# One attention program with eight gate rows beside it, and half of the decay masks on POOL

## The edit

The attention's states, outputs and norm become one program, `stage_third_gla`, that goes head by head and does the last eight of the sixteen gate rows between its steps. Those eight rows leave the jobs of the stages before (`jobs` is 56 long in place of 64; the slices stay at 24, 34 and the end), so each later row moves eight places forward, and the weight stream is laid out in the new order. The norm multiplies the output by its gain and by r straight out of PSUM, and the reciprocal root of all four heads is taken in one tile. The tiles of the attention and of the state-space stage share memory, and the first loads of the state-space stage are issued inside the attention's program (`SsmLoads`). In the state-space stage the backward direction's masks are multiplied by POOL, the forward direction's by VectorE as before. The functions `stage_gla_states` and `stage_gla_out` are gone.

```diff
+def stage_third_gla(nc, core, feed, h, ps, jobs, tiles, merged, ssm):
+    v_tok, b, attn = tiles
+    q, k = merged[:, 0:4], merged[:, 4:8]
+    k_tok = merged[:].rearrange("p (h d) (c n) -> p h d c n", h=4, c=4)
+    with ExitStack() as ctx:
+        s = core.scope(nc, ctx, "mix")
+        rows_ = Rows(nc, core, s, feed, h, ps[:, 0:2], jobs)
+        kd, edge = s.sb("kd", [P, 4, 2, T]), s.sb("edge", [P, 2, 4, 4])
+        states = s.sb("states", [P, 2, 2, 4, 256])
+        sq, mean = s.sb("sq", [P, 2, T]), s.sb("mean", [P, T])
+        many = len(jobs)
...
+        def now(d, i):
+            return 3 - i if d else i
+        with nc.Block() as block:
+            @block.sync
+            def _(sp):
+                def load_start(hd):
+                    if hd >= 2:
+                        sp.wait_ge(mixed, 2 * (hd - 1))
+                    for d in range(2):
+                        sp.dma_start(states[:, hd % 2, d, now(d, 0)], dram["start"][4 * d + hd]
+                                     ).then_inc(start_in[hd % 2], 16)
+                for hd in range(2):
+                    load_start(hd)
+                ssm.load_x(sp, 0, 0)
+                ssm.load_x(sp, 0, 1)
+                ssm.load_b(sp, 0)
+                rows_.sync(sp, 2)
+                for hd in range(4):
+                    sp.wait_ge(turned, 2 * hd + 2)
+                    sp.dma_start(kd[:, hd], rows(dram["z"][Z3["r"] + 2 * hd * P:Z3["r"] + 2 * (hd + 1) * P])
+                                 ).then_inc(r_in[hd], 16)
+                    rows_.sync(sp, 3 + hd)
+                    if hd < 2:
+                        load_start(hd + 2)
+                rows_.sync(sp, many - 1)
+                sp.wait_ge(mixed, 8)
+                ssm.load_c(sp, 0)
+                ssm.load_cum(sp, 0, 0)
+                ssm.load_cum(sp, 0, 1)
+                rows_.sync(sp, many + 1)
+                ssm.load_cum(sp, 0, 2)
+                ssm.load_cum(sp, 0, 3)
+                ssm.load_start(sp, 0)
+                ssm.load_e(sp, 0, 0)
+                rows_.all_stored(sp)
+            @block.gpsimd
+            def _(pool):
+                feed.split_lo(pool, feed.index(*jobs[-1][:2]) + feed.cut)
+            @block.tensor
+            def _(pe):
+                def turn(hd, d):
+                    n = 2 * hd + d
+                    pe.wait_ge(weighted, d + 1)
+                    if n:
+                        pe.wait_ge(copied, n)
+                    for c in range(4):
+                        at = slice(c * P, (c + 1) * P)
+                        last = nc.tensor.transpose(ps[:, 2, at], kd[:, hd, d, at], core.ident[:])
+                    last.then_inc(turned, 1)
+                def products(hd):
+                    pe.wait_ge(copied, 2 * hd + 2)
+                    for m in range(6):
+                        n, i, d = 6 * hd + m, m // 2, m % 2
+                        if n >= 2:
+                            pe.wait_ge(advanced, n - 1)
+                        nc.tensor.matmul(ps[:, 6 + d, :256], k_tok[:, hd, d, now(d, i)],
+                                         v_tok[:, now(d, i), hd * 256:(hd + 1) * 256], start=True, stop=True
+                                         ).then_inc(product_, 1)
+                def mix(hd):
+                    pe.wait_ge(advanced, 6 * hd + 6)
+                    pe.wait_ge(scaled, 2)
+                    for e in range(2):
+                        n = 2 * hd + e
+                        if n >= 2:
+                            pe.wait_ge(gained, n - 1)
+                        to = slice(hd * 256 + e * P, hd * 256 + (e + 1) * P)
+                        for c in range(4):
+                            at = slice(c * P, (c + 1) * P)
+                            nc.tensor.matmul(ps[:, 4 + e, at], v_tok[:, c, to], attn[:, hd, c], start=True, stop=False)
+                            for d in range(2):
+                                last = nc.tensor.matmul(ps[:, 4 + e, at], states[:, hd % 2, d, c, e * P:(e + 1) * P],
+                                                        b[:, d, hd, at], start=False, stop=d == 1)
+                        last.then_inc(mixed, 1)
+                def sums(hd):
+                    for e in range(2):
+                        pe.wait_ge(squared, 2 * hd + e + 1)
+                        last = nc.tensor.matmul(ps[32 * hd:32 * hd + 32, 3], core.ones[:, 48:80], sq[:, e],
+                                                start=e == 0, stop=e == 1)
+                    last.then_inc(summed, 1)
+                rows_.tensor(pe, 2)
+                turn(0, 0)
+                turn(0, 1)
+                for hd in range(4):
+                    products(hd)
+                    if hd < 3:
+                        turn(hd + 1, 0)
+                    rows_.tensor(pe, 3 + hd)
+                    if hd < 3:
+                        turn(hd + 1, 1)
+                    if hd:
+                        sums(hd - 1)
+                    mix(hd)
+                rows_.tensor(pe, many - 1)
+                sums(3)
+                rows_.tensor(pe, many)
+                pe.wait_ge(rooted, 1)
+                pe.wait_ge(advanced, 24)
+                pe.wait_ge(gained, 8)
+                for hd in range(4):
+                    nc.tensor.matmul(ps[:, 4 + hd], core.pick[:, hd], mean[:], start=True, stop=True).then_inc(wide, 1)
+            @block.scalar
+            def _(act):
+                a = nc.scalar
+                def square(hd):
+                    for e in range(2):
+                        n = 2 * hd + e
+                        act.wait_ge(mixed, n + 1)
+                        if hd:
+                            act.wait_ge(summed, hd)
+                        a.activation(sq[:, e], ps[:, 4 + e], ACT.Square).then_inc(squared, 1)
+                for d in range(2):
+                    act.wait_ge(diffed, d + 1)
+                    a.activation(kd[:, :, d], kd[:, :, d], ACT.Exp).then_inc(exped, 1)
+                    a.activation(b[:, d], b[:, d], ACT.Exp).then_inc(exped, 1)
+                rows_.scalar(act, 1)
+                a.activation(edge[:], edge[:], ACT.Exp).then_inc(exped, 1)
+                rows_.scalar(act, 2)
+                for hd in range(4):
+                    rows_.scalar(act, 3 + hd)
+                    square(hd)
+                rows_.scalar(act, many - 1)
+                act.wait_ge(inverted, 1)
+                a.activation(mean[:], mean[:], ACT.Sqrt).then_inc(rooted, 1)
+                rows_.scalar(act, many + 1)
+            @block.vector
+            def _(dve):
+                v = nc.vector
+                def copy(hd):
+                    for d in range(2):
+                        dve.wait_ge(turned, 2 * hd + d + 1)
+                        v.tensor_copy(k_tok[:, hd, d].rearrange("p c n -> p (c n)"), ps[:, 2]).then_inc(copied, 1)
+                def advance(hd):
+                    dve.wait_ge(start_in[hd % 2], 32 * (hd // 2 + 1))
+                    if hd >= 2:
+                        dve.wait_ge(mixed, 2 * (hd - 1))
+                    for m in range(6):
+                        n, i, d = 6 * hd + m, m // 2, m % 2
+                        dve.wait_ge(product_, n + 1)
+                        if i:
+                            dve.wait_ge(advanced, n - 1)
+                        v.scalar_tensor_tensor(out=states[:, hd % 2, d, now(d, i + 1)],
+                                               in0=states[:, hd % 2, d, now(d, i)],
+                                               scalar=edge[:, d, hd, now(d, i):now(d, i) + 1], in1=ps[:, 6 + d, :256],
+                                               op0=ALU.mult, op1=ALU.add).then_inc(advanced, 1)
+                def gain(hd):
+                    dve.wait_ge(r_in[hd], 16)
+                    for e in range(2):
+                        n = 2 * hd + e
+                        dve.wait_ge(mixed, n + 1)
+                        dve.wait_ge(squared, n + 1)
+                        v.scalar_tensor_tensor(out=merged[:, n], in0=ps[:, 4 + e], scalar=core.v("gla_norm_w", e),
+                                               in1=kd[:, hd, e], op0=ALU.mult, op1=ALU.mult).then_inc(gained, 1)
+                for d in range(2):
+                    view = b[:, d].rearrange("p h (c t) -> p h c t", t=P)
+                    v.tensor_copy(edge[:, d], view[:, :, :, 0 if d else P - 1]).then_inc(picked, 1)
+                    dve.wait_ge(picked, d + 1)
+                    v.tensor_tensor(kd[:, :, d].rearrange("p h (c t) -> p h c t", t=P),
+                                    edge[:, d].unsqueeze(3).broadcast_to([P, 4, 4, P]), view, ALU.subtract
+                                    ).then_inc(diffed, 1)
+                for d in range(2):
+                    dve.wait_ge(exped, 2 * d + 1)
+                    v.tensor_tensor(kd[:, :, d], kd[:, :, d], k, ALU.mult).then_inc(weighted, 1)
+                    dve.wait_ge(exped, 2 * d + 2)
```

(168 more changed lines are left out.)

28 lines of the change are left out of this document (6 added, 22 removed).

## What the kernel has to compute

```python
# gated linear attention: 4 heads, keys of 128, values of 256
b = jnp.cumsum(gi, axis=1)
b_last = b[:, -1]
diff = b[:, :, None] - b[:, None, :]
decay = jnp.exp(jnp.where(mask, diff, -jnp.inf))
att = jnp.einsum('bthk,bshk,btshk->bhts', qi, ki, decay)
o = jnp.einsum('bhts,bshv->bthv', att, vi) + jnp.einsum('bthk,bhkv->bthv', qi * jnp.exp(b), S)
S_new = jnp.exp(b_last)[..., None] * S + jnp.einsum(
    'bshk,bshv->bhkv', ki * jnp.exp(b_last[:, None] - b), vi)
...
o_a = rms_norm_3(o_a, lp['gla_norm_w']) * jax.nn.silu(r).reshape(Bn, L, GLA_HEADS, GLA_DV)
y_a = o_a.reshape(Bn, L, GLA_V) @ lp['w_pa']
...
# SSD: 4 groups of 8 heads
cum = jnp.cumsum(ai, axis=1)
seg = cum[:, :, None] - cum[:, None, :]
Lm = jnp.exp(jnp.where(mask, seg, -jnp.inf))
cb = jnp.einsum('btgn,bsgn->btsg', ci, bi)
y = jnp.einsum('btsg,btsge,bsgep->btgep', cb, Lm, xi)
y = y + jnp.einsum('btgn,bgenp->btgep', ci, S) * jnp.exp(cum)[..., None]
...
merged = jax.nn.sigmoid(gate_a) * y_a + jax.nn.sigmoid(gate_b) * y_b
```

## The kernel as it stood

| | us |
|---|---|
| time, median of 3 runs | 3735.53 (3728.41 to 3740.5) |
| the profiled execution: its time, its span | 3745.38, 3743.6 |
| busy in the span: PE, DVE, ACT, POOL | 3299.8, 2127.4, 1254.7, 1309.0 |
| last transfer of the levels' rows to the first VectorE operation of the attention's states | 2784.96 to 2797.72 |
| VectorE's last operation of the attention | 2874.59, 4.42 long |

### Profiler output for the unedited kernel

One profiled execution on the slowest core, in us unless ns is written; L12 is line 12 of the kernel. 1 busy time (PEld: TensorE's weight loads), 2 busy tenths in 40 slices (PEclk: granted clock), 3 DMA queues, 4 the chain that ended last, 5 costly groups with the idle time before them and its releaser, 6 DMA issues. The chain is left out here.

```text
span 3743.6 us, 44769 instructions
## 1 busy us (share of the span) xinstructions
PE 3299.8 (88%) x17808; PEld 2646.6 (71%) x17808; DVE 2127.4 (57%) x2550; ACT 1254.7 (34%) x1908; POOL 1309.0 (35%) x609
## 2 busy tenths in 40 slices
PE   7989998999898898988999788887976767789997
PEld 5767776888766678867888577656865646668885
DVE  6375955888755584445656546455985665541112
ACT  4223343323244322333323332333442354332222
POOL 3324343444332234343444343225630101134442
PEclk9989998999999999999999899988998878899998
DMA  3213353474332255443343223323322544322221
GB/s 112 85 60 118 122 175 122 155 250 149 128 104 79 95 140 161 145 150 130 126 172 105 94 82 119 117 76 108 110 101 83 165 141 152 121 82 88 103 83 69
DMA packets 237103, 447.07 MB, mean 119 GB/s; under 512 B 59632, under 2 KB 119728, under 8 KB 230112
## 3 DMA queue, kind: packets, MB, share of 16 engines
q1 hardware_dynamic: 229824, 433.73, 34.9%
q10 hardware_dynamic: 7072, 10.49, 0.7%
HBM read 394.78 MB, written 49.37 MB: 119 GB/s over the span
## 5 line engine op out<-in xcount | busy, mean ns | idle before, releaser
L356 POOL TENSOR_TENSOR third_feed_lo<-third_feed_raw,third_feed_hi 128x1024 fp32r<-128x1024 f32 (+3 forms) x191 | 441.5, 2314 | 999.5 <-ACT third_feed_hi L349 986.3
L356 POOL TENSOR_TENSOR second_feed_lo<-second_feed_raw,second_feed_hi 128x1024 fp32r<-128x1024 f32 (+3 forms) x182 | 404.6, 2224 | 667.2 <-ACT second_feed_hi L349 638.0
L356 POOL TENSOR_TENSOR first_feed_lo<-first_feed_raw,first_feed_hi 128x1024 fp32r<-128x1024 f32 (+4 forms) x182 | 394.7, 2172 | 601.4 <-ACT first_feed_hi L349 591.6
L349 ACT ACTIVATE third_feed_hi<-third_feed_raw 128x1024 fp32r<-128x1024 f32 (+3 forms) x191 | 190.9, 1001 | 306.1 <-PE ffn_low L275 79.1
L273 PE MATMUL third_in_ps<-third_in_h_hi,third_feed_hi 128*128 128x512 f32 (+1 forms) x584 | 242.7, 416 | 38.6 <-DVE third_in_h_lo L2982 19.2
L349 ACT ACTIVATE second_feed_hi<-second_feed_raw 128x1024 fp32r<-128x1024 f32 (+3 forms) x182 | 173.9, 956 | 211.1 <-PE ffn_low L275 70.8
L274 PE MATMUL third_in_ps<-third_in_h_lo,third_feed_hi 128*128 128x512 f32 (+1 forms) x584 | 235.2, 403 | 0.0
L273 PE MATMUL mixer_acc<-first_h_hi,first_feed_hi 128*128 128x512 f32 x544 | 224.4, 412 | 12.2 <-DVE first_h_lo L428 7.4
L275 PE MATMUL third_in_ps<-third_in_h_hi,third_feed_lo 128*128 128x512 f32 (+1 forms) x584 | 234.6, 402 | 0.0
L349 ACT ACTIVATE first_feed_hi<-first_feed_raw 128x1024 fp32r<-128x1024 f32 (+4 forms) x182 | 168.4, 929 | 192.9 <-PE mixer_acc L275 66.1
L518 DVE SCALAR_TENSOR_TENSOR ffn_ada_sum<-ffn_ada_w,cond,ffn_ada_sum 128x512 f32<-128x512 f32 x196 | 218.9, 1133 | 4.0
(11 more groups left out here) (772 smaller groups left out, 8339.9 us busy)
## 6 DMA issues: line engine op xcount, KB each, us to landing
third_feed_raw<-in_stream SPq DMA_DIRECT2D x156, 512.0 KB, 3.3
second_feed_raw<-in_stream SPq DMA_DIRECT2D x130, 512.0 KB, 3.4
first_feed_raw<-in_stream SPq DMA_DIRECT2D x120, 512.0 KB, 3.3
ffn_ada_w<-in_w_ada SPq DMA_DIRECT2D x48, 1024.0 KB, 5.1
ssm_seg<-scratch_cum SPq DMA_DIRECT2D x32, 512.0 KB, 6.5
scratch_gates<-mixer_gate ACTq DMA_DIRECT2D x32, 256.0 KB, 2.1
mix_gin<-scratch_gates SPq DMA_DIRECT2D x32, 256.0 KB, 3.0
ssm_e<-scratch_ecum SPq DMA_DIRECT2D x64, 128.0 KB, 4.3
```

The source lines that it names most:

```text
L349: self.nc.scalar.activation(self.hi[:, p % self.cut, :n], self.raw[:, p % self.deep, :n], ACT.Copy).then_inc(self.cut_hi, 1)
L356: eng.tensor_tensor(self.lo[:, p % self.cut, :n], self.raw[:, p % self.deep, :n], self.hi[:, p % self.cut, :n].bitcast(F32), ALU.subtract) ...
```

## Expected

It took TensorE to set the levels, with VectorE close, and the attention to leave TensorE idle. Levels 36 us gained, attention 10 lost, loads 12 gained, masks 0: about 38 us gained, 3697 us, range 3668 to 3724.

## On the chip

The kernel needs nearly the same time, 0.31% less.

| | before | after |
|---|---|---|
| time, median | 3736.57 us (6 runs) | 3723.99 us (6 runs, 3718.18 to 3729.56) |
| ratio, 95% interval | | 0.9969 (0.9956 to 0.9981) |
| span of the profiled execution | 3743.6 us | 3716.4 us |
| busy PE, DVE, ACT, POOL | 3299.8, 2127.4, 1254.7, 1309.0 | 3298.9, 2121.9, 1254.8, 1364.1 |

A forecast was written before the change was run, and what follows sets the result against it.

The forecast's parts named there:

- 36 us out of the levels: Levels stage: loses 43.5 us of rows, TensorE time falls almost to VectorE's, other rows move forward; 36 us gained.
- The attention grows by 10 us, to nearly 100 us: Attention: 107 us of matmuls, rows, waits and tail, less overlap at its beginning; nearly 100 us against 90 us.
- 43.5 us of TensorE: Attention: time of the eight gate rows moved in, at 5.45 us for a row of 24.
- 44 us of matmuls: Attention: the new stage's own TensorE matmuls, about 44 us.
- some 12 us of waits in the heads: Attention: some 4 us at each of three later heads, where VectorE's gain, then the chunk step, holds TensorE.
- 8 us of tail: Attention's end: a tail of about 8 us that nothing covers.
- TensorE's idle time as room for the rows: Attention: eight gate rows enter a stage that leaves TensorE idle, working 51 of 90 us.
- 12 us from the loads ahead: State-space part: finds its first tiles loaded; about 7 us at its first product, 5 us more behind it.
- the wait of the first product: State-space part's start: a 15.0 us wait for a tile, about 7 us of it beyond the attention's last operations.
- the loads behind it: State-space part: 5 us more gained for what came in behind the first tile.
- Nothing from the masks: State-space part: 16 VectorE operations of 1.2 us go, 16 of POOL at about 2.4 us come; near nothing.
- The way named for a slower end: Attention heads 12 us more each, POOL masks holding VectorE and feed 1.5 us each; 34 us loss, 3770 us.

The follow-up runs named there:

- the ratios with and without the rows: Loads put back in the changed kernel: 0.9988 against the kernel before; gate rows put back: 0.9967; both rows and loads put back: 0.9991, 3736.64 us.
- the second traces: Unchanged repeats of both kernels: the kernel before 3737.44 us, ratio 1.0; the changed kernel 3724.23 us, ratio 0.9969.

## Review

### Why the prediction was right or wrong

The direction was right, and the gain was a third of what was forecast: 12.6 us (ratio 0.9969, interval 0.9956 to 0.9981) against 38 us. The main cause of the gain that there is: the state-space part finds its first tiles loaded. With those loads put back alone the kernel took 3734.65 us, ratio 0.9988 of the kernel before, so they are worth 0.19% to 0.24% of the time, 7 to 9 us by the ratios with and without the rows. The main cause of the missing gain: the eight gate rows cost in the attention what they save in the levels, 32.3 us there against 35.2 us here. With the rows alone put back in the stages before, the kernel took 3723.76 us (ratio 0.9967), as long as the changed kernel.

- **36 us out of the levels: right.** TensorE set this stage, with VectorE close behind. Eight rows fewer take 35.2 us from it (230.1 to 194.9 us). The wait for the start states between levels and attention gave another 6 us (236.5 to 230.1 us), which the forecast had counted in the attention. From the levels' first exponential to their last VectorE operation it is 36 us less (228.4 and 192.3 us).
- **The attention grows by 10 us, to nearly 100 us: wrong, the step that failed.** From the levels' last VectorE operation, which ends near 2746 us, to the state-space part's first split at 2863.6 us it is some 118 us; in the kernel before, the same stretch took 90.6 us. It grew by 27 us, not 10. The forecast took the rows nearly in full, 43.5 us of TensorE less some overlap at the beginning; 32.3 us of that stays exposed, so this term was not too small. The program takes 115.0 us from its own first VectorE operation with the rows and 82.7 us without them. What was too small is the attention itself. The forecast gave it 44 us of matmuls, some 12 us of waits in the heads and 8 us of tail, 64 us; without the rows it takes 82.7 us, as long as the two old blocks together (82.5 us between the same landmarks). TensorE is busy 55.0 us of these, at a mean clock of 0.86, and idle 27.7 us. With the rows it is busy 99.7 us of 115.0 us, so the rows filled 12.4 us of the idle time.
- **TensorE's idle time as room for the rows: right only in part.** The forecast argued that the rows enter a stage that leaves TensorE idle, 39 of 90 us in the kernel before. But a row is done where it stands in TensorE's program, and most of that idle time lay at the start and in the norm at the end. The kernel before, in four stretches of 20 us (length, then busy PE, PEld, DVE, ACT, POOL, mean clock, DMA share, GB/s):

```profile
2800.00:2820.00 20.00, 8.33 (x38) 6.51 (x39) 18.38 (x21) 7.52 (x6) 0.00 (x0) 0.59 0.00 1
2820.00:2840.00 20.00, 19.16 (x131) 17.62 (x130) 11.99 (x27) 0.00 (x0) 0.00 (x0) 1.00 0.31 106
2840.00:2860.00 20.00, 16.93 (x123) 13.13 (x121) 4.74 (x7) 5.55 (x9) 0.00 (x0) 1.00 0.00 1
2860.00:2880.00 20.00, 6.99 (x16) 4.17 (x16) 15.98 (x20) 1.31 (x3) 0.27 (x2) 0.60 0.00 0
```

  In the new program a head without a row has TensorE busy 11.58 us of 13.67 us, so the row put into it hides about 1 us of itself: a head takes 18.07 us with it.
- **Where the 32 us stand**, by the VectorE operations of the two traces, with the rows and without: the start up to the first state update 21.8 and 17.9 us; the four heads 71.2 and 51.4 us; from the last gain to the norm's last pass 12.5 and 7.4 us; from there to the first split 9.5 and 6.1 us, where the last loads of the state-space part wait behind the last row's store. The start holds two rows and hides most of them, though it pays a half-speed beginning: the first matmuls follow each other at 0.43 us (the 1.2 GHz level, after an idle 7.07 us) and from 2754.96 us at 0.23 us (the 2.4 GHz level). The Trainium skill, page "TensorE: Matmul & The Clock Gate", section "What's actually happening", gives these two states, 1.2 GHz after idle time and 2.4 GHz once busy. The trace agrees: 0.43 and 0.23 us for the same matmul, and a granted clock of 0.78 in the 20 us from 2746 us.
- **12 us from the loads ahead: near in size, but not where the forecast put most of it.** The state-space part shortens by 9.5 us (409.8 to 400.3), and by 12.4 us between the second traces (410.9 to 398.5). Against that, 3 to 4 us are paid at the block's end, where SP issues the last loads behind the last row's store: the attention is 122.3 us with them and 118.8 us without. The forecast took 7 of its 12 us from the wait of the first product. That product began 4.4 us after VectorE's last operation of the attention in the kernel before (2883.4 and 2879.0 us), and still 4.0 us after it in the changed kernel (2863.0 and 2859.0 us), where SP's issues hold the block's end. The gain came from the loads behind it, counted at 5 us: from the state-space part's first decay weights to the second half of its scaled x it took 16.4 us before and takes 5.4 us now. That the sum came out near 12 us is luck in part.
- **Nothing from the masks: right.** With all masks on VectorE the time is 3724.64 us, against 3724.23 us for the changed kernel on the same chip. One trace has the state-space part 4 us longer that way; the times don't show it. POOL's masks took 2.56 us each, near the 2.4 us of the forecast.
- **The way named for a slower end** (12 us more in each head, and POOL's masks holding VectorE) did not come. A head takes 4 to 6 us more with its row than without, and the masks cost nothing that the times show.

What stays open: the stage lengths put the changed kernel 18 to 21 us ahead (735.9 and 737.3 us against 717.5 and 716.0), the clocked times 12.6 us with an interval from 7 to 16 us. The rest of the span, unchanged code, came out anywhere from 2998 to 3012 us in the traces of this study, so the difference can't be placed.

### What to carry to other kernels

Idle time of an engine is room for other work only where that work can stand in its program order: measure the busy share between the very steps where it would be put, not over the stage. When work moves from a stage that an engine sets to one where it is said to be idle, run the new stage once without that work; here this one kernel shows that the fused program alone takes 82.7 us where the forecast's sum gave it 64, and that the move is worth nothing that the times can tell (each ratio's interval is about 5 us either way). Loading the next stage's first tiles a stage ahead was the cheap part of the change and brought most of its gain, and where they are issued matters: behind the last row's store they held the block's end by 3 to 4 us. Issuing them all ahead of that store would be the next thing to try; no run here shows it with the rows in place.

### What the runs showed of the hardware

- VectorE and POOL can hold each other up. The multiplication of two 128x2048 tiles took 2.29 us and, beside POOL's splits, 4.45 us (2.28 us at the same place in the kernel with the gate rows put back, where POOL has no split); two POOL splits took 7.91 us beside it, where single ones in the heads took 2.35 us each. The Trainium skill, page "SBUF — State Buffer", section "Who interferes with whom", says that a VectorE instruction with two inputs from SBUF contends with a GpSimd instruction that reads SBUF; the trace agrees, with the 2.2 us that the multiplication lost.
- Issuing transfers is work of SP that can end a block: the last eight load issues of the attention program took 7.8 us, from 2854.5 to 2862.3 us, longer than the VectorE work beside them.
